# Square sums begun in PSUM and a first tile scaled by an unrefined root, in a streaming-encoder block on eight cores

## The chip, the cores and the metric

The kernel runs on the 8 NeuronCores of one Trainium2 chip as one program per core. The time is the device time of the slowest core in microseconds; a kernel's time is the median of its runs. Engines are named as in the profile: PE is TensorE (PEld its weight loads), DVE is VectorE, ACT is ScalarE, POOL is GpSimd, SP issues DMAs.

## The reference

One layer of a hybrid encoder on a residual stream `h` of 2048 tokens by 1024 features, float32. Cut to what matters here:

```
u = rms_norm(h, g_pre_mix);  z = u @ w_in          # GLU | q | k | v | gates
c = silu(layer_norm(conv31(a * sigmoid(b)), g, b));  y_conv = c @ w_conv_out
y_attn = windowed attention with rotary q, k       @ w_attn_out
y = sig(gA) * y_conv + sig(gB) * y_attn
h = h + rms_norm(y @ w_out, g_post_mix)
gate, val = split(rms_norm(h, g_pre_ffn) @ w_up)
h = h + rms_norm((gelu(conv3(gate)) * val) @ w_down, g_post_ffn)
h = h + (p @ w_ple) * sigmoid(h @ w_ple_gate)
rms_norm(x, g) = x * rsqrt(mean(x * x) + 1e-6) * g
```

## The kernel before

Every core takes 256 tokens with a halo (W = 384 columns for the input part, T = 258 from the residual on) and does the whole layer alone, features on the 128 partitions, tokens along the free axis. D = 1024 is eight tiles (KD_), the conv's 512 are four (NC). A PSUM bank holds one tile `ps[:, b]`.

**Weights** stream through eight slots as blocks of eight 128x128 tiles. SP loads a block into `w_stage`, ScalarE rounds it to float32r `w_hi` (L437 whole, L444 in parts), GpSimd computes the rest `w_lo = w_stage - w_hi` in pieces (L412), and TensorE multiplies hi by hi, hi by lo and lo by hi (L831, L832, L835; L847 where several output tiles share a block; one block is 24 products). Activations are split alike: ScalarE writes the `_hi` tile, VectorE the `_lo` tile. SP reloads a slot when TensorE is done with it. The order on each engine is the order in which the program is written; semaphores join them.

**Norms.** There are five: X (input), LN (conv), POST (after the mix), PRE (ahead of the feed-forward) and PF (after it). ScalarE squares the tiles (`square`, L456), VectorE adds them up (`add_square`, L1182), the last add leaving the sum in SBUF (`ssum`). The first of these adds reads two SBUF tiles; the later ones read the running sum from a PSUM bank (`RUN_BANK`) and a square from SBUF. TensorE multiplies the sum by a matrix of ones (L901, L905, L910), which leaves the total on every partition in bank BC. ScalarE then takes an approximate root (`root`, L460) and its square (L463), and VectorE refines it in three steps (`norm_root`, L1191, L1194, L1196). In POST and PF the eighth square goes to TensorE straight (`sums_of_last`). The sums of PRE are taken by TensorE in the midst of the block that makes the third value tile of the feed-forward (`up(2, ...)`, the sixth block of `w_up`).

**Behind POST** the residual is made tile by tile: VectorE scales a tile by gain and root (`mid_scaled`, L1446), adds `h` (`mid_add`, L1451), ScalarE rounds and squares it (`h_split`, L648, L456), VectorE writes the rest (`h_rest`, L1455), and TensorE starts on `w_up` (L847) as hi and lo of a tile are there. While the root is made, TensorE works on the per-layer embedding (`ple_tiles`, L1049 to L1051; ScalarE evicts it in four pieces, `ple_evict`, L638) and on idle products that keep it busy (`keep_warm`, L893). PF is built alike (`h3_scaled`, `h3_add`, `h3_round`, `h3_rest`) ahead of the gate products of `w_ple_gate`.

**The input part** is a chain on VectorE: sums of X, rotary angles, `norm_root`, the GLU tiles (L1278, L1283, with ScalarE's sigmoid between), taps of the 31-wide conv (L1261, the first of a tile from two SBUF tiles), then the rotary tiles `kT` and `q_block` (L1300 to L1308) with ScalarE's sines and swaps between, for which TensorE waits inside the q, k, v blocks.

Of the kernel before, what the change touches and what calls it, by code (L numbers as in the profile page):

```python
# [123 lines left out]
def build_kernel(nc, x, p, positions, weights, columns, identity, out):  # L124
    with ExitStack() as ctx:
# [86 lines left out]
        ones = sb("ones", [P, P], F32)  # L212
# [41 lines left out]
        PG_BANK = 4, 5, 6, 0, 2, 1, 3, 7  # L254
        H3_BANK = 2, 1, 3
# [60 lines left out]
        def sems(names):  # L316
# [11 lines left out]
        SETUPS = 2  # L328
        x_squared, x_summed, u_hi_ready, u_lo_ready = sems(
# [16 lines left out]
            "y2_out last_out mid_step h_mid u2_hi u2_lo halo_kept")  # L346
        r_post_kept, h_step, h_kept, h3_kept, last_down = sems(
# [80 lines left out]
        def _(act):  # L428
# [29 lines left out]
            def root(kind, at, count, n):  # L458
                act.wait_ge(sums_ready, kind + 1)
                copy(r_row[:, 0:n], bank(at, n), ACT.Abs_reciprocal_sqrt, bias=column("eps"),  # L460
                     scale=1.0 / count).then_inc(row_root, 1)
                act.wait_ge(row_root, kind + 1)
                copy(r_sq[:, 0:n], r_row[:, 0:n], ACT.Square).then_inc(row_square, 1)  # L463

            def warm_root():
                copy(warmed[:, :], ones[:, 0:1], ACT.Abs_reciprocal_sqrt)
# [157 lines left out]
            def out_square(j):  # L624
                if j < KD_ - 1:
                    act.wait_ge(y2_out, j + 1)
# [35 lines left out]
            def down_square(j):  # L662
                if j < KD_ - 1:
                    act.wait_ge(dn_out, j + 1)
# [40 lines left out]
            root(X, X_SUM, D, W)  # L705
# [47 lines left out]
            root(LN, BC, CONV, T)  # L753
# [17 lines left out]
            root(POST, BC, D, T)  # L771
# [11 lines left out]
            root(PRE, BC, D, T)  # L783
# [21 lines left out]
            root(PF, BC, D, OWN)  # L805
# [17 lines left out]
        def _(pe):  # L823
# [62 lines left out]
            def warm_up(n):  # L886
                for _ in range(n):
                    nc.tensor.matmul(bank(GLU_BANK[1][0], W), ones[:, :], warm[:, :], start=True, stop=True)

            def keep_warm(to):  # L890

                for _ in range(5):
                    nc.tensor.matmul(bank(to, P), ones[:, :], ones[:, :], start=True, stop=True)  # L893

            def x_sums():
                pe.wait_ge(x_summed, KD_ - 1)
                nc.tensor.matmul(bank(X_SUM, W), ones[:, :], ssum[:, :], start=True, stop=True).then_inc(sums_ready, 1)

            def token_sums(kind, count):
                pe.wait_ge(added[kind], count - 1)  # L900
                nc.tensor.matmul(bank(BC), ones[:, :], ssum[:, 0:T], start=True, stop=True).then_inc(sums_ready, 1)  # L901

            def sums_but_last(kind, n):
                pe.wait_ge(added[kind], KD_ - 2)
                nc.tensor.matmul(bank(BC, n), ones[:, :], ssum[:, 0:n], start=True, stop=False)  # L905

            def sums_of_last(kind, n):
                pe.wait_ge(squared[kind], KD_)
                last = sq_post[:, KD_ - 1] if kind == POST else sq[:, (KD_ - 1) % 2, 0:n]
                nc.tensor.matmul(bank(BC, n), ones[:, :], last, start=False,  # L910
# [125 lines left out]
            def conv_mean():  # L1036
                pe.wait_ge(ln_summed, NC - 1)
                pe.wait_ge(ao_lo, SUB + 1)
                nc.tensor.matmul(bank(BC), ones[:, :], ssum[:, 0:T], start=True, stop=True).then_inc(mean_ready, 1)

            def ple_tiles(half, between=None):
# [3 lines left out]
                for j in range(4 * half, 4 * half + 4):  # L1045
                    to = ps[:, PLE_BANK[j // 2], ds(OWN * (j % 2), OWN)]
# [83 lines left out]
            attention_outs(0, lambda: token_sums(LN, NC))  # L1130
# [13 lines left out]
            up(2, lambda: token_sums(PRE, KD_))  # L1144
# [18 lines left out]
        def _(dve):  # L1163
# [9 lines left out]
            def add_square(kind, j, n=T):  # L1173

                if j == 0:
                    return
                dve.wait_ge(squared[kind], j + 1)
                if j >= 2:
                    dve.wait_ge(added[kind], j - 1)
# [6 lines left out]
            def norm_root(kind, sums, count, n, there):  # L1186
# [604 lines left out]
```

## Time and profile before

| | us |
|---|---|
| median of three runs | 396.61 (396.53 to 396.80) |
| the profiled execution, whole | 395.82 |
| its span on the slowest core (7) | 394.0 |
| spans of the other cores | 391.2 to 393.0 |
| TensorE busy on core 7 | 380.1 |
| VectorE, ScalarE, GpSimd busy | 234.5, 240.6, 321.0 |

The span runs from the first to the last instruction of a core; the profiled execution's 395.82 us have the launch around it. The rows below are of core 7 unless they say otherwise. A wait is put down to the engine whose signal came last.

### The profile page before, as it was taken

What the parts mean: (1) busy time and instruction counts of PE and PEld (TensorE: products, weight loads), DVE (VectorE), ACT (ScalarE), POOL (GpSimd) and SP (SyncE); (2) the same over time, 40 slices, a digit from 0 to 9 for tenths busy, and PEclk for the clock granted to TensorE, in tenths of its full rate; (3) what the DMA queues carried; (4) which work ended last, traced back from release to release, by engine and by line L of the source; (5) the groups of instructions that cost most, each with busy time, mean ns of one, the idle gap of its engine ahead of it and who ended that gap; (6) DMA issues with size and microseconds to landing.
All of it is one profiled execution on the core that took longest, in us unless ns stands there. A gap on an engine that the chain in (4) does not pass through costs nothing.

```text
span 394.0 us, 7849 instructions; the slowest of 8 cores (391.2 to 394.0 us)
## 1 busy us (share of the span) xinstructions
PE 380.1 (96%) x3051; PEld 371.5 (94%) x3051; DVE 234.5 (60%) x533; ACT 240.6 (61%) x441; POOL 321.0 (81%) x300
## 2 busy tenths in 40 slices
PE   6999979999999999997999999999999999999996
PEld 3989969999999999997999999999999999999996
DVE  1399998998988643499456777755553002111942
ACT  3677596799597844781645655666666234447741
POOL 1777897579999796996369999999999798699950
PEclk9899999999999999999899999999999999999999
DMA  7997543445356656546366565655555565566111
GB/s 188 320 305 215 162 160 109 158 150 157 127 160 167 209 167 204 166 136 185 107 167 205 171 201 171 192 182 177 198 166 206 168 201 175 198 174 199 69 42 67
DMA packets 20340, 67.75 MB, mean 172 GB/s; under 512 B 2384, under 2 KB 3792, under 8 KB 20304
## 3 DMA queue, kind: packets, MB, share of 16 engines
q1 hardware_dynamic: 18432, 64.63, 52.5%
q10 hardware_dynamic: 1872, 2.63, 2.3%
q8 instruction: 24, 0.39, 0.5%
q14 instruction: 12, 0.10, 0.1%
HBM read 66.20 MB, written 1.05 MB: 171 GB/s over the span
## 4 chain that ended last, share of the span: by engine, by line
PE 79%; DVE 11%; DMA 4%; ACT 3%; issue 2%; SPq 0%; DVEq 0%; ACTq 0%
PE ps L831 16%; PE ps L835 16%; PE ps L832 16%; PE ps L847 14%; DMA w_stage<-in_weights 4%; PE ps L1082 3%; PE ps L1083 3%; PE ps L1081 3%; DVE ps L1261 2%; DVE ps L1182 2%; PE ps L1032 1%; PE ps L1011 1%; PE ps L1027 1%; PE ps L1005 1%; PE ps L1004 1%
## 5 line engine op out<-in xcount | busy, mean ns | idle before, releaser
L412 POOL TENSOR_TENSOR w_lo<-w_stage,w_hi 128x512 fp32r<-128x512 f32 (+1 forms) x294 | 319.0, 1126 | 58.2 <-ACT w_hi L437 46.9
L437 ACT ACTIVATE w_hi<-w_stage 128x1024 fp32r<-128x1024 f32 x114 | 115.9, 1051 | 34.5 <-PE ps L847 18.4
L831 PE MATMUL ps<-y_hi,w_hi 128*128 128x258 f32 (+1 forms) x384 | 94.4, 283 | 0.0
L832 PE MATMUL ps<-y_lo,w_hi 128*128 128x258 f32 (+1 forms) x384 | 94.3, 283 | 0.0
L831 PEld LDWEIGHTS ps<-y_hi,w_hi 128*128 128x128 f32 x384 | 73.1, 190 | 0.1
L832 PEld LDWEIGHTS ps<-y_lo,w_hi 128*128 128x128 f32 x384 | 72.7, 189 | 0.1
L835 PE MATMUL ps<-y_hi,w_lo 128*128 128x258 f32 (+1 forms) x384 | 54.2, 284 | 0.0
L835 PEld LDWEIGHTS ps<-y_hi,w_lo 128*128 128x128 f32 x384 | 49.9, 191 | 0.0
L831 PE MATMUL ps<-u_hi,w_hi 128*128 128x258 f32 (+1 forms) x176 | 45.6, 293 | 2.9 <-DVE q_block L1308 1.6
L1261 DVE SCALAR_TENSOR_TENSOR ps<-conv_in,col,ps 128x258 f32<-128x258 f32 x112 | 46.6, 483 | 0.1
L832 PE MATMUL ps<-u_lo,w_hi 128*128 128x258 f32 (+1 forms) x176 | 44.4, 286 | 0.0
L831 PEld LDWEIGHTS ps<-u_hi,w_hi 128*128 128x128 f32 x176 | 33.1, 188 | 4.6 <-DVE q_block L1308 1.8
L832 PEld LDWEIGHTS ps<-u_lo,w_hi 128*128 128x128 f32 x176 | 33.1, 188 | 0.0
L1434 DVE COPY acc<-ps 128x256 f32<-128x256 f32 x7 | 2.9, 420 | 43.9 <-PE ps L847 28.4
L1474 DVE SCALAR_TENSOR_TENSOR g_conv<-ps,col,g_conv 128x256 f32<-128x256 f32 x22 | 10.7, 484 | 26.5 <-ACT g_conv L653 26.5
L835 PE MATMUL ps<-u_hi,w_lo 128*128 128x258 f32 (+1 forms) x176 | 25.4, 286 | 0.0
L1082 PE MATMUL ps<-f_lo,w_hi 128*128 128x256 f32 x88 | 24.8, 281 | 0.0
L1083 PE MATMUL ps<-f_hi,w_lo 128*128 128x256 f32 x88 | 24.7, 281 | 0.0
L1081 PE MATMUL ps<-f_hi,w_hi 128*128 128x256 f32 x88 | 24.6, 280 | 0.0
L835 PEld LDWEIGHTS ps<-u_hi,w_lo 128*128 128x128 f32 x176 | 23.2, 188 | 0.0
L656 ACT ACTIVATE g_act<-g_conv 128x256 f32<-128x256 f32 x22 | 9.2, 419 | 22.5 <-DVE g_conv L1477 22.5
L653 ACT ACTIVATE g_conv<-ps,col 128x256 f32<-128x256 f32 x22 | 12.2, 557 | 7.4 <-DVE ps L1472 7.4
(224 smaller groups left out, 718.8 us busy)
## 6 DMA issues: line engine op xcount, KB each, us to landing
w_stage<-in_weights SPq DMA_DIRECT2D x120, 512.0 KB, 3.7
x_win<-in_x ACTq DMA_DIRECT2D x4, 384.0 KB, 10.4
w_stage<-in_weights SPq DMA_DIRECT2D x4, 256.0 KB, 7.6
out_h<-x_win ACTq DMA_DIRECT2D x8, 128.0 KB, 1.9
p_feat<-in_p SPq DMA_DIRECT2D x1, 256.0 KB, 16.3
pos_i<-in_positions SPq DMA_DIRECT2D x1, 192.0 KB, 14.2
col<-in_columns SPq DMA_DIRECT2D x1, 132.0 KB, 14.5
ident<-in_identity SPq DMA_DIRECT2D x1, 64.0 KB, 16.8
```

The lines of the kernel that those rows point to most:

```text
L412: last = nc.gpsimd.tensor_tensor(w_lo[:, slot, part], w_stage[:, slot, part], w_hi[:, slot, part].bitcast(F32), ALU.subtract)
L437: copy(w_hi[:, n % SLOTS], w_stage[:, n % SLOTS], ACT.Copy).then_inc(hi_ready["act"], 1)
L653: copy(g_conv[:, t % 2], ps[:, up_bank(t)[0], REACH:T], ACT.Identity, bias=column("ffn_b", t), scale=column("ffn_w", FTAPS * t + 2)).then_ ...
L831: nc.tensor.matmul(to, w_hi[:, slot, k], hi[:, k, cols], start=(k == 0), stop=False)
L832: nc.tensor.matmul(to, w_hi[:, slot, k], lo[:, k, cols], start=False, stop=False)
L835: last = nc.tensor.matmul(to, w_lo[:, slot, k], hi[:, k, cols], start=False, stop=(k == 7))
L847: return nc.tensor.matmul(bank(banks[o], width), w[:, (n0 + i) % SLOTS, k % per_block * n + o], x[:, k, cols[o]], start=start, stop=stop)
L1081: nc.tensor.matmul(to, w_hi[:, slot, at % 8], f_hi[:, k], start=(k == 0), stop=False)
L1082: nc.tensor.matmul(to, w_hi[:, slot, at % 8], f_lo[:, k], start=False, stop=False)
L1083: last = nc.tensor.matmul(to, w_lo[:, slot, at % 8], f_hi[:, k], start=False, stop=(k == NF - 1))
L1261: V.scalar_tensor_tensor(dst, src, column("conv_w", t + j * TAPS), old, ALU.mult, ALU.add).then_inc(conv_tap, 1)
L1474: V.scalar_tensor_tensor(g_conv[:, n], gate[:, 1:1 + OWN], column("ffn_w", FTAPS * t + 1), g_conv[:, n], ALU.mult, ALU.add).then_inc(tap1_ ...
```

## The change

*Scale in the matrix.* The matrix of ones becomes `half_d`, filled with -0.5/D, and for LN `half_conv`, filled with -0.5/CONV, written by a memset of VectorE behind the other two, for which TensorE waits before the conv's mean. The totals then come out as -0.5 times the mean. ScalarE takes the root with scale -2.0, and VectorE's first step (multiply and add, L1191) falls away: one `scalar_tensor_tensor` does the rest of it together with the second step, in all five norms.

*Running sums.* ScalarE writes one square of each of LN, POST, PRE and PF into the running sum's PSUM bank, and every add reads that bank. It is square 0 in LN, POST and PF and square 7 in PRE (`RUN_FROM`). For it ScalarE waits until that bank is free: in POST and PF for the second tile's copy, in PRE for `h_rest` of tile 6.

*Tile 0 of POST and PF* stays in the PSUM bank in which TensorE left it. VectorE scales it by gain and ScalarE's unrefined root into `sq[:, 0]` ahead of the refining step, multiplies by the refinement after it and adds `h`, and only then finishes the root for the other tiles. Banks are renumbered for this.

*ScalarE's order.* The second and the fourth eviction of `ple` move behind tile 0's rounding. The rounding of the sixth block of `w_up`, done whole ahead of tile 0 before, is done in quarters behind tiles 1 to 4; the next block follows in halves behind tiles 5 and 6, and the two after it behind tile 7.

On VectorE, from the last add of POST to the rest of tile 1, before:

```order
L1182 TENSOR_TENSOR ssum<-ps,sq_post 128x258
L1191 TENSOR_SCALAR ps<-ps 128x258
L1194 TENSOR_TENSOR ps<-ps,r_sq 128x258
L1196 SCALAR_TENSOR_TENSOR ps<-ps,r_row 128x258
L1446 SCALAR_TENSOR_TENSOR ps<-acc,col,ps 128x258
L1451 TENSOR_TENSOR ps<-x_win,ps 128x258
L1446 SCALAR_TENSOR_TENSOR ps<-acc,col,ps 128x258
L1451 TENSOR_TENSOR ps<-x_win,ps 128x258
L1455 SCALAR_TENSOR_TENSOR y_lo<-ps,col,y_hi 128x258
L1446 SCALAR_TENSOR_TENSOR ps<-acc,col,ps 128x258
L1451 TENSOR_TENSOR ps<-x_win,ps 128x258
L1455 SCALAR_TENSOR_TENSOR y_lo<-ps,col,y_hi 128x258
```

and in the changed kernel:

```order
L1196 TENSOR_TENSOR ssum<-ps,sq_post 128x258
L1456 SCALAR_TENSOR_TENSOR sq<-ps,col,r_row 128x258
L1208 SCALAR_TENSOR_TENSOR ps<-ps,r_sq 128x258
L1461 SCALAR_TENSOR_TENSOR ps<-ps,sq 128x258
L1490 TENSOR_TENSOR ps<-x_win,ps 128x258
L1212 SCALAR_TENSOR_TENSOR ps<-ps,r_row 128x258
L1485 SCALAR_TENSOR_TENSOR ps<-acc,col,ps 128x258
L1490 TENSOR_TENSOR ps<-x_win,ps 128x258
L1494 SCALAR_TENSOR_TENSOR y_lo<-ps,col,y_hi 128x258
L1485 SCALAR_TENSOR_TENSOR ps<-acc,col,ps 128x258
L1490 TENSOR_TENSOR ps<-x_win,ps 128x258
L1494 SCALAR_TENSOR_TENSOR y_lo<-ps,col,y_hi 128x258
```

Tile 0's add stands fourth behind the sum where it stood fifth; the rest of tile 1 (the last row) stands eleventh in both.

On VectorE, the adds of PRE (`r_x` here is the kept root of POST), before and then in the changed kernel:

```order
L1632 COPY r_x<-ps 128x258
L1182 TENSOR_TENSOR ps<-sq_pre 128x258
L1182 TENSOR_TENSOR ps<-ps,sq_pre 128x258 x5
L1182 TENSOR_TENSOR ssum<-ps,sq_pre 128x258
L1191 TENSOR_SCALAR ps<-ps 128x258
L1194 TENSOR_TENSOR ps<-ps,r_sq 128x258
L1196 SCALAR_TENSOR_TENSOR r_pre<-ps,r_row 128x258
```

```order
L1671 COPY r_x<-ps 128x258
L1196 TENSOR_TENSOR ps<-ps,sq_pre 128x258 x6
L1196 TENSOR_TENSOR ssum<-ps,sq_pre 128x258
L1208 SCALAR_TENSOR_TENSOR ps<-ps,r_sq 128x258
L1212 SCALAR_TENSOR_TENSOR r_pre<-ps,r_row 128x258
```

There are seven adds in both; the one without a PSUM operand is gone, and one step of the root.

The diff, cut to what is spoken of:

```diff
-        RUN_BANK = {LN: 6, POST: 2, PRE: 6, PF: 4}
-        LAST_ADDED = {LN: NC - 1, POST: KD_ - 2, PRE: KD_ - 1, PF: KD_ - 2}
-        MID_BANK = 6, 5, 4
-        WO_BANK = 2, 3, 6, 7, 0, 1, 4, 5
-        PLE_BANK = 6, 4, 6, 0
+        RUN_BANK = {LN: 6, POST: 3, PRE: 6, PF: 5}
+        RUN_FROM = {LN: 0, POST: 0, PRE: KD_ - 1, PF: 0}
+        LAST_ADDED = {LN: NC - 1, POST: KD_ - 2, PRE: KD_ - 2, PF: KD_ - 2}
+        MID_BANK = 6, 4, 5
+        WO_BANK = 6, 3, 2, 7, 0, 1, 4, 5
+        PLE_BANK = 4, 5, 6, 0
...
-                if slots is sq and j >= 2:
-                    act.wait_ge(added[kind], j - 1)
-                copy(slots[:, j if slots is not sq else j % 2, 0:n], src, ACT.Square).then_inc(squared[kind], 1)
+                if slots is sq and j >= 3:
+                    act.wait_ge(added[kind], j - 2)
+                to = bank(RUN_BANK[kind], n) if j == RUN_FROM[kind] else slots[:, j if slots is not sq else j % 2, 0:n]
+                copy(to, src, ACT.Square).then_inc(squared[kind], 1)
...
-                     scale=1.0 / count).then_inc(row_root, 1)
+                     scale=-2.0).then_inc(row_root, 1)
...
-                    act.wait_ge(y2_out, j + 1)
+                    act.wait_ge(y2_out, max(j, 1) + 1)
...
+                if j == RUN_FROM[PRE]:
+                    act.wait_ge(u2_lo, j)
...
             ple_evict(0)
-            round_blocks(B_UP + LEAD)
-            ple_evict(1)
             for j in range(KD_):
                 h_split(j)
-                if 1 <= j < 5:
-                    round_part(B_UP + LEAD, j - 1, 4)
-                elif 6 <= j:
-                    round_part(B_UP + LEAD + 1, j - 6, 2)
+                if j == 0:
+                    ple_evict(1)
+                elif j < 5:
+                    round_part(B_UP + LEAD - 1, j - 1, 4)
+                elif j < 7:
+                    round_part(B_UP + LEAD, j - 5, 2)
+            round_blocks(B_UP + 1 + LEAD + 1)
...
             ple_evict(2)
-            ple_evict(3)
             for j in range(KD_):
                 h3_round(j)
+                if j == 0:
+                    ple_evict(3)
...
+                    if j == 2:
+                        pe.wait_ge(last_out, 1)
...
-                V.tensor_tensor(ssum[:, 0:n] if j == LAST_ADDED[kind] else running,
-                                slots[:, 0, 0:n] if j == 1 else running,
+                V.tensor_tensor(ssum[:, 0:n] if j == LAST_ADDED[kind] else running, running,
...
+                if scale_first is not None:
+                    scale_first()
                 step = bank(sums, n)
-                V.tensor_scalar(step, step, -0.5 / count, -0.5 * EPS, ALU.mult, ALU.add).then_inc(row_step, 1)
-                dve.wait_ge(row_step, 2 * kind + 1)
                 dve.wait_ge(row_square, kind + 1)
-                V.tensor_tensor(step, step, r_sq[:, 0:n], ALU.mult).then_inc(row_step, 1)
-                dve.wait_ge(row_step, 2 * kind + 2)
+                V.scalar_tensor_tensor(step, step, -0.5 * EPS, r_sq[:, 0:n], ALU.add, ALU.mult).then_inc(row_step, 1)
+                dve.wait_ge(row_step, kind + 1)
+                if first is not None:
+                    first()
...
+            def mid_scale_first():
+                dve.wait_ge(y2_out, 1)
+                V.scalar_tensor_tensor(first_part[:, 0:T], h_new(0), column("g_post_mix", 0), r_row[:, 0:T],
+                                       ALU.mult, ALU.mult).then_inc(part_scaled, 1)
+
+            def mid_first():
+                dve.wait_ge(part_scaled, 1)
+                V.scalar_tensor_tensor(h_new(0), bank(BC), 1.5, first_part[:, 0:T], ALU.add, ALU.mult).then_inc(mid_step, 1)
+                mid_add(0)
...
-            V.memset(ones[:, :], 1.0).then_inc(setup, 1)
+            V.memset(half_d[:, :], -0.5 / D).then_inc(setup, 1)
             V.memset(warm[:, :], 0.0).then_inc(setup, 1)
+            V.memset(half_conv[:, :], -0.5 / CONV).then_inc(conv_setup, 1)
```

## Rows read from the trace of the kernel before

**Rows 1.** The page: busy us, share of the span, instructions, by engine.

```profile
PE 380.1 (96%) x3051; PEld 371.5 (94%) x3051; DVE 234.5 (60%) x533; ACT 240.6 (61%) x441; POOL 321.0 (81%) x300
```

**Rows 2.** TensorE's waits: line, for whom, us in total, times, longest.

```profile
PE ps L901 <- DVE ssum L1182: 2.2, 1, 2.2
PE ps L831 <- DVE q_block L1308: 1.6, 1, 1.6
...
PE ps L831 <- DVE kT L1305: 1.3, 1, 1.3
```

**Rows 3.** The cores: span and mean granted TensorE clock.

```profile
core 1: 392.8 us, clock 0.993
...
core 7: 394.0 us, clock 0.991
```

**Rows 4.** VectorE's timeline, input part: start, us, line, out<-in, count, [idle before].

```profile
27.50 0.57 DVE L1191 TENSOR_SCALAR ps<-ps 128x384 f32<-128x384 f32 x1
28.10 0.57 DVE L1194 TENSOR_TENSOR ps<-ps,r_sq 128x384 f32<-128x384 f32 x1
...
37.21 1.27 DVE L1261 SCALAR_TENSOR_TENSOR ps<-conv_in,col,conv_acc 128x258 f32<-128x258 f32 x1
```

**Rows 5.** GpSimd's timeline, two runs of back-to-back instructions.

```profile
36.90 10.21 POOL L412 TENSOR_TENSOR w_lo<-w_stage,w_hi 128x512 fp32r<-128x512 f32 x8 [0.63 <-ACT w_hi L437]
...
153.99 29.72 POOL L412 TENSOR_TENSOR w_lo<-w_stage,w_hi 128x512 fp32r<-128x512 f32 x36 [3.07 <-ACT w_hi L437]
```

**Rows 6.** VectorE's timeline, 163 to 187 us.

```profile
165.48 0.43 DVE L1191 TENSOR_SCALAR ps<-ps 128x258 f32<-128x258 f32 x1 [2.33 <-ACT r_row L460]
165.95 0.43 DVE L1194 TENSOR_TENSOR ps<-ps,r_sq 128x258 f32<-128x258 f32 x1
...
169.59 0.43 DVE L1451 TENSOR_TENSOR ps<-x_win,ps 128x258 f32<-128x258 f32 x1
169.93 0.48 DVE L1455 SCALAR_TENSOR_TENSOR y_lo<-ps,col,y_hi 128x258 fp32r<-128x258 f32 x1
...
177.85 6.16 DVE L1182 TENSOR_TENSOR ps<-sq_pre 128x258 f32<-128x258 f32 x1
184.11 2.59 DVE L1182 TENSOR_TENSOR ps<-ps,sq_pre 128x258 f32<-128x258 f32 x5
```

**Rows 7.** TensorE's timeline on core 7.

```profile
170.46 0.75 PE L847 MATMUL ps<-y_lo,w_hi 128*128 128x258 f32 x4
...
184.82 0.28 PE L832 MATMUL ps<-y_lo,w_hi 128*128 128x256 f32 x1
187.29 1.23 PE L901 MATMUL ps<-ssum,ones 128*128 128x258 f32 x2 [2.19 <-DVE ssum L1182]
...
190.75 0.28 PE L831 MATMUL ps<-y_hi,w_hi 128*128 128x258 f32 x1
...
366.77 0.71 PE L847 MATMUL ps<-y_hi,w_hi 128*128 128x256 f32 x4
```

**Rows 8.** Busy us by engine in a stretch, then granted clock, DMA share, GB/s.

```profile
187.20:190.60 3.40, 3.31 (x13) 3.13 (x14) 1.33 (x4) 0.96 (x3) 0.00 (x0) 0.50 0.00 0
```

**Rows 9.** TensorE's timeline on core 1.

```profile
185.02 0.28 PE L831 MATMUL ps<-y_hi,w_hi 128*128 128x256 f32 x1
185.14 0.28 PE L832 MATMUL ps<-y_lo,w_hi 128*128 128x256 f32 x1
187.59 0.70 PE L901 MATMUL ps<-ssum,ones 128*128 128x258 f32 x2 [2.17 <-DVE ssum L1182]
...
189.55 0.28 PE L831 MATMUL ps<-y_hi,w_hi 128*128 128x258 f32 x1
```

**Rows 10.** ScalarE's timeline on core 7.

```profile
173.20 0.42 ACT L444 ACTIVATE w_hi<-w_stage 128x256 fp32r<-128x256 f32 x1
...
188.55 0.48 ACT L460 ACTIVATE r_row<-ps,col 128x258 f32<-128x258 f32 x1 [10.01 <-PE ps L901]
...
365.74 0.60 ACT L638 ACTIVATE ple<-ps 128x512 f32<-128x512 f32 x1 [0.81 <-PE ps L1051]
```

More of the change, by code:

```diff
@@ L211, in build_kernel @@
         ident = sb("ident", [P, P], F32)
-        ones = sb("ones", [P, P], F32)
+        half_d = sb("half_d", [P, P], F32)
+        half_conv = sb("half_conv", [P, P], F32)
         col = sb("col", [P, NCOL], F32)
@@ L328, in build_kernel @@
         SETUPS = 2
+        conv_setup = sem("conv_setup")
         x_squared, x_summed, u_hi_ready, u_lo_ready = sems(
@@ L465, in warm_root @@
             def warm_root():
-                copy(warmed[:, :], ones[:, 0:1], ACT.Abs_reciprocal_sqrt)
+                copy(warmed[:, :], half_d[:, 0:1], ACT.Abs_reciprocal_sqrt)
             def x_tiles(k):
@@ L704, in _ @@
             act.wait_ge(const_loaded, 16)
-            root(X, X_SUM, D, W)
+            root(X, X_SUM, W)
             for j in range(NC):
@@ L752, in _ @@
             warm_root()
-            root(LN, BC, CONV, T)
+            root(LN, BC, T)
             for j in range(NC):
@@ L804, in _ @@
                 down_square(j)
-            root(PF, BC, D, OWN)
+            root(PF, BC, OWN)
             ple_evict(2)
-            ple_evict(3)
             for j in range(KD_):
                 h3_round(j)
+                if j == 0:
+                    ple_evict(3)
                 if j % 2:
@@ L909, in sums_of_last @@
                 last = sq_post[:, KD_ - 1] if kind == POST else sq[:, (KD_ - 1) % 2, 0:n]
-                nc.tensor.matmul(bank(BC, n), ones[:, :], last, start=False,
+                nc.tensor.matmul(bank(BC, n), half_d[:, :], last, start=False,
                                  stop=True).then_inc(sums_ready, 1)
@@ L1036, in conv_mean @@
             def conv_mean():
+                pe.wait_ge(conv_setup, 1)
                 pe.wait_ge(ln_summed, NC - 1)
                 pe.wait_ge(ao_lo, SUB + 1)
-                nc.tensor.matmul(bank(BC), ones[:, :], ssum[:, 0:T], start=True, stop=True).then_inc(mean_ready, 1)
+                nc.tensor.matmul(bank(BC), half_conv[:, :], ssum[:, 0:T], start=True, stop=True).then_inc(mean_ready, 1)
             def ple_tiles(half, between=None):
@@ L1129, in _ @@
             gate_b_block(KD_ - 1, conv_mean)
-            attention_outs(0, lambda: token_sums(LN, NC))
+            attention_outs(0, lambda: token_sums(LN, NC, half_conv))
             for i in range(1, KD_ // 2):
@@ L1434, in down_copy, with h3_scale_first, h3_first @@
                 V.tensor_copy(acc[:, j, 0:OWN], bank(DN_BANK[j], OWN)).then_inc(dn_out, 1)
+            first_part = sq[:, 0]
+            def mid_scale_first():
[6 more added lines that the diff above has]
+                mid_add(0)
+            def h3_scale_first():
+                dve.wait_ge(dn_out, 1)
+                V.scalar_tensor_tensor(first_part[:, 0:OWN], h3_new(0), column("g_post_ffn", 0), r_row[:, 0:OWN],
+                                       ALU.mult, ALU.mult).then_inc(part_scaled, 1)
+            def h3_first():
+                dve.wait_ge(part_scaled, 2)
+                V.scalar_tensor_tensor(h3_new(0), bank(BC, OWN), 1.5, first_part[:, 0:OWN], ALU.add,
+                                       ALU.mult).then_inc(h3_step, 1)
+                h3_add(0)
             def mid_scaled(j):
@@ L1443, in mid_scaled @@
                     dve.wait_ge(last_out, 1)
-                if j in (0, 2):
-                    dve.wait_ge(ple_out, 1 + j // 2)
+                if j < 3:
+                    dve.wait_ge(ple_out, j)
                 V.scalar_tensor_tensor(h_new(j), acc[:, j], column("g_post_mix", j), bank(BC),
@@ L1624, in _ @@
                     add_square(POST, j - 3)
-            norm_root(POST, BC, D, T, bank(BC))
-            for j in range(KD_):
+            norm_root(POST, BC, T, bank(BC), mid_scale_first, mid_first)
+            for j in range(1, KD_):
                 mid_scaled(j)
                 mid_add(j)
-                if j:
-                    h_rest(j - 1)
+                h_rest(j - 1)
             h_rest(KD_ - 1)
@@ L1635, in _ @@
                 add_square(PRE, j)
-            norm_root(PRE, BC, D, T, r_pre[:, :])
+            norm_root(PRE, BC, T, r_pre[:, :])
             dve.wait_ge(halo_kept, 1)
@@ L1646, in _ @@
                 add_square(PF, j, OWN)
-            norm_root(PF, BC, D, OWN, bank(BC, OWN))
-            for j in range(KD_):
+            norm_root(PF, BC, OWN, bank(BC, OWN), h3_scale_first, h3_first)
+            for j in range(1, KD_):
                 h3_scaled(j)
                 h3_add(j)
-                if j:
-                    h3_rest(j - 1)
+                h3_rest(j - 1)
             h3_rest(KD_ - 1)
```

44 lines of the change are left out of this document (23 added, 21 removed).

## The prediction

> **What bounds the kernel now.** I read the busy table of the page first: TensorE is busy 96% of the span [rows 1], so only what makes it wait, or run slowly, can be given back. The list of its waits comes next. Past the start it has three of any size [rows 2]: 1.3 and 1.6 us for rotary results of VectorE (kT, q_block) ahead of the attention part, and 2.2 us for `ssum`, the square sum ahead of the feed-forward part. All three are waits for VectorE. Only a VectorE instruction on the way to one of them is worth anything. The cores then matter, since the slowest sets the time: core 7 spans 394.0 us, core 1 392.8 us [rows 3].
>
> The third wait is read from three timelines. VectorE's shows the first of seven adds of squares, the one with both operands in SBUF, taking 6.16 us from 177.85, where the five behind it take 2.59 us together [rows 6]. GpSimd's run of 36 instructions, which began at 153.99, ends at 183.71 [rows 5]; the slow add ends 0.30 us later. TensorE starts its last product at 184.82, then nothing until the seventh add is done and the sums start at 187.29, and the next block only at 190.75 [rows 7]. In that stretch core 7's granted clock is 0.50, the 1.2 GHz level [rows 8], after 2.2 us of idling. Core 1 idles as long, but does sums and rest of the block in 1.96 us (187.59 to 189.55) against core 7's 3.46 [rows 7, 9]: it kept the higher level.
>
> **The change, part by part.** *Input norm.* One of three VectorE steps goes. A step costs 0.60 us there (27.50 to 28.10, [rows 4]). It heads the chain of VectorE and ScalarE that ends at kT and q_block, and both waits of TensorE there are longer than 0.60. So -0.60. The chain holds taps with two SBUF operands, such as the one at 37.21 that took 1.27 us [rows 4] inside GpSimd's run of eight (36.90 to 47.11, 1.28 us each, [rows 5]). An arrival 0.60 earlier could wait for the same end of a GpSimd instruction, or catch the one before: bounds 0 and -1.6, the longer wait. I take 0.60, because GpSimd's run waits for roundings that ScalarE does behind sigmoids of this same chain, so both sides move together.
>
> *Conv norm.* A step and a contended add go, but TensorE waits for nobody between the rotary results and the slow sum [rows 2]: 0. Its new wait for `half_conv` is met by a memset some 115 us earlier, ahead of VectorE's first wait: 0.
>
> *Post-mix norm.* Eleven VectorE instructions stand before y_lo of tile 1 in both kernels: three steps and eight of the tiles before; scaling, step, tile 0's product and add, the root, and six of the tiles now. Tile 0 comes a place earlier, tile 1 does not, and TensorE waits for tile 1: its products with y_lo start at 170.46, as that instruction (169.93, 0.48 long) ends [rows 6, 7]. What differs is the links. An instruction that needs the one ahead starts 0.47 us after it (165.48 to 165.95), one that doesn't 0.34 (169.59 to 169.93) [rows 6]. One more link is free now: 0.13 us. The last norm is built alike: 0.13. Bounds 0 and 0.5 each, the second if tile 0 set the pace. There the fourth eviction of `ple` moves behind tile 0's rounding and copy, and TensorE waits for it before the gate products. It ran from 365.74 for 0.60 us [rows 10], and the first product was at 366.77 [rows 7]. Tile 0's rounding comes half a microsecond earlier and the eviction a microsecond later, so it ends about where that product starts: 0, and at most 0.6 lost if ScalarE is late.
>
> *Norm ahead of the feed-forward part.* All seven adds now read PSUM, so each costs what the five cost, 2.59 / 5 = 0.52. Begun at 177.85 they end at about 181.5. TensorE asks just behind 184.82, so the wait is gone with 3 us to spare. At the full clock the sums and the rest of the block took core 1 1.96 us; with 0.12 for an ordinary step (185.02 to 185.14, [rows 9]) the stretch from the last product to the next block is 2.08. It was 4.41 on core 1 (185.14 to 189.55) and 5.93 on core 7 (184.82 to 190.75) [rows 7, 9]. Gain: 2.33 and 3.85, the difference being the clock. Next due is the root, wanted by TensorE in the second block behind: ScalarE took it 1.26 us after the sums began (188.55, [rows 10]) and two steps follow, so it is there a block ahead.
>
> By the Trainium skill (SBUF — State Buffer, "SBUF: two separate sides") VectorE with two SBUF inputs and GpSimd take turns at a shared port pair, a whole instruction at a time, and the loser waits out that one instruction. The tap agrees with this, the add, which lasts to the end of the whole run, does not; by the rule the gain of this part would be the first rival's.
>
> *ScalarE's roundings.* One whole block's rounding leaves the place ahead of tile 0 and is done in quarters behind tiles 1 to 4; each later one slips a place. Queued behind are GpSimd's `w_lo` of those blocks. The quarters are in the queue already (0.42 us at 173.20, [rows 10]), so that block is ready near 173.6. GpSimd needs 4 pieces of 0.83 us (29.72 / 36, [rows 5]), so to 176.9; TensorE opens the block of the slow sums only after 183 [rows 7]. Cover some 6 us: 0, and a block's 3.3 us if it were gone. ScalarE then idles 10.01 us before the root [rows 10], so nothing behind it slips. The first post-mix square now waits for the second copy: about 0.4 us for ScalarE and for GpSimd's run, under the same cover. No DMA and no SP instruction moves; slots come free with TensorE's blocks, as before.
>
> **Sum.** Core 7: 0.60 + 0.13 + 3.85 + 0.13 = 4.71, to 389.3. Core 1: 0.60 + 0.13 + 2.33 + 0.13 = 3.19, to 389.6. The slowest falls from 394.0 to 389.6: 4.4 us. The profiled execution took 395.82, so 391.4; the median, 396.61, lies 0.79 above it, so **392.2 us**. It rests on the slowest core of an ordinary execution having had the low clock, as here; if not, 3.2 us come off, 393.4. With the first and the two small terms at zero as well it is 396.61 - 2.33 = 394.3. With 1.6 for the first term it is 391.2.
>
> **The rivals.**
> *Most of the 6 us is not the operands'.* A two-SBUF instruction waits for one GpSimd instruction, as the tap did: 1.27 us against 0.52 for an add with a PSUM operand, so 0.75 lost [rows 4, 6]. The other 5 us of the first add have another cause, which holds whichever add comes first until GpSimd's run is over. For it: the tap, inside a run too, was let in [rows 4, 5]. Against: nothing else of that add differs from the five behind it, if these came after the run [rows 6]. Then 0.75 comes back of the third wait, with 0.6 and 0.26 elsewhere: 396.61 - 1.6 = 395.0, and 395.8 if nothing comes back there. (This is what the Trainium skill's rule above would give.)
>
> *The hold moves to a tap: slower.* Two-SBUF taps remain on the path in the input stage. If the one at 37.21, arriving 0.6 us earlier, is held as the add was, to 0.30 behind the run's end at 47.11 [rows 5], it ends 8.9 us later than now (37.21 + 1.27 = 38.48). The chain to kT and q_block has no slack, as TensorE waits for it already [rows 2], so 392.2 + 8.9 = 401.1. It decides from the point where GpSimd starts its next instruction without letting VectorE in. For: it was seen once, for 6 us. Against: the taps there got in, and both engines move together.
>
> *The first norm's step is worth nothing*: 392.8, inside the range.
>
> **How the numbers follow.** Forecast (391.2 to 394.3): 0.80. First rival: 0.08, of which 0.06 by the 0.2% (0.8 us) or more that a measurement of this kernel can tell from no change. Held tap: 0.05. Elsewhere 0.07: 0.03 better than the range or little worse, 0.01 at no change, 0.03 slower by a late rounding or eviction that costs TensorE its clock. Faster: 0.80 + 0.06 + 0.03 = 0.89; same 0.02 + 0.01 = 0.03; slower 0.05 + 0.03 = 0.08. The range is the forecast's own, which leaves 0.20 out.
>
> **What would show it.** Right: seven adds of about 0.43 us, complete by about 181; no wait of TensorE for `ssum`; granted clock 1.0 there on all cores; the wait for kT down to 0.7 us, with that for q_block still at 1.6 since TensorE reaches it earlier; the products with y_lo of tile 1 about 0.1 us earlier against the sums of their norm; spans of the cores closer together. Wrong: a first add still microseconds long; a tap that lasts 2 us or more; a wait of TensorE for `w_lo`, for `ple` or for `r_pre`; or the gap gone with another of the same length behind it.

## The result, and the profile after

The changed kernel takes **391.21 us** (390.8 to 391.21) against 396.61 (395.58 to 396.8): a ratio of 0.9877, 95% interval 0.9855 to 0.9898. The medians differ by 5.4 us, the ratio stands for 4.9; forecast were 4.4, to 392.2, so the time lies 1.0 below the forecast, at the very end of its range (391.2). Two of the changed kernel's five runs (406.9 and 407.27 us), one of the other's five (407.68) and all three of b_early_break below (413.6 to 414.7) had cores at a lower granted clock; ranges and ratios leave such runs out, while the two medians count them and are 390.97 and 396.57 without them. The profiled execution took 390.8 us. Its cores, as in [rows 3]:

```profile
core 1: 388.7 us, clock 0.996
...
core 5: 389.0 us, clock 0.996
...
core 7: 388.2 us, clock 0.996
```

TensorE's waits on core 5, now the slowest, against [rows 2]: the one for `ssum` ahead of the feed-forward part is off the list (the `ssum` that is left is the first norm's). The wait for kT went from 1.3 to 0.7, that for q_block stayed at 1.6.

```profile
PE ps L841 <- DVE q_block L1324: 1.6, 1, 1.6
...
PE ps L907 <- DVE ssum L1230: 0.9, 1, 0.9
PE ps L841 <- DVE kT L1321: 0.7, 1, 0.7
```

The place of the third wait is shown next, in VectorE's, GpSimd's and TensorE's timelines of core 5. Against [rows 6] the add of 6.16 us is gone: six adds take 3.11 us, and the seventh ends at 180.56. Against [rows 5] GpSimd's run is cut in two at 172.76, where it waited 0.21 us for a rounding. Against [rows 7] the sums start 0.12 us behind the last product.

```profile
176.58 0.42 DVE L1671 COPY r_x<-ps 128x258 f32<-128x258 f32 x1
176.91 3.11 DVE L1196 TENSOR_TENSOR ps<-ps,sq_pre 128x258 f32<-128x258 f32 x6
180.13 0.43 DVE L1196 TENSOR_TENSOR ssum<-ps,sq_pre 128x258 f32<-128x258 f32 x1
...
172.76 10.60 POOL L416 TENSOR_TENSOR w_lo<-w_stage,w_hi 128x256 fp32r<-128x256 f32 x12 [0.21 <-ACT w_hi L448]
...
183.87 0.28 PE L842 MATMUL ps<-y_lo,w_hi 128*128 128x256 f32 x1
183.99 0.60 PE L911 MATMUL ps<-ssum,half_d 128*128 128x258 f32 x2
184.24 0.47 PE L841 MATMUL ps<-y_hi,w_hi 128*128 128x256 f32 x1
```

The granted clock there is 1.00, against 0.50 in [rows 8] (busy us by engine, then clock, DMA share, GB/s):

```profile
184.00:185.70 1.70, 1.70 (x15) 1.64 (x14) 0.00 (x1) 0.90 (x2) 0.00 (x0) 1.00 0.75 277
```

The span can be cut at the products that read `ssum`, one pair for each norm and one for the conv's mean. The start takes 22.9 to 25.5 us, depending on the core. Behind it most cores agree to some hundredths in each stage (the exceptions are the clock, and the cores told of under a_steps), so a stage shows what medians don't. The slowest core of either execution, in us:

| stage | core 7 before | core 5 after | difference | forecast |
|---|---|---|---|---|
| start to sums of X | 25.20 | 25.28 | +0.08 | 0 |
| to the conv's mean | 89.68 | 89.06 | -0.62 | -0.60 |
| to the sums of POST, past LN's | 48.95 | 48.76 | -0.19 | 0 |
| to the last product ahead of PRE's sums | 20.99 | 20.78 | -0.21 | -0.13 |
| to the next block | 5.94 | 1.98 | -3.96 | -3.85 |
| to the sums of PF | 171.11 | 171.10 | -0.01 | 0 |
| to the end | 32.17 | 32.02 | -0.15 | -0.13 |
| span | 394.03 | 388.97 | -5.06 | -4.71 |

### The profile page after: what moved, and what is told of

Read it like the earlier page. It is cut to its first block, busy times and chain, and to the rows that moved or that the text cites. A ratio compares the mean times of both kernels' runs of the same rounds, so it can differ in the third digit from the quotient of the medians.

```text
span 389.0 us, 7844 instructions; the slowest of 8 cores (386.7 to 389.0 us)
## 1 busy us (share of the span) xinstructions
PE 378.1 (97%) x3051; PEld 369.9 (95%) x3051; DVE 225.3 (58%) x531; ACT 240.5 (62%) x441; POOL 320.3 (82%) x300
## 4 chain that ended last, share of the span: by engine, by line
PE 83%; DVE 8%; DMA 4%; ACT 3%; issue 1%; SPq 0%; DVEq 0%; ACTq 0%
PE ps L857 17%; PE ps L841 16%; PE ps L842 16%; PE ps L845 16%; DMA w_stage<-in_weights 4%; PE ps L1095 3%; PE ps L1096 3%; PE ps L1094 3%; DVE ps L1277 2%; PE ps L1042 1%; PE ps L1037 1%; PE ps L1021 1%; PE ps L1015 1%; PE ps L1014 1%; PE ps L1038 1%
```

## The experiments

Three bear on what the 6 us add needs. The text calls a run of GpSimd unbroken while each instruction follows the one before at once. When a VectorE instruction arrives in such a run, the instructions that the run has already done, without the one that is running, are said to be behind it.

**PRE's sum from two SBUF tiles again, in the changed kernel (a_pre_sbuf).**

```
-                if j == RUN_FROM[kind]:
+                if j == 0:
...
-                V.tensor_tensor(ssum[:, 0:n] if j == LAST_ADDED[kind] else running, running,
+                V.tensor_tensor(ssum[:, 0:n] if j == LAST_ADDED[kind] else running,
+                                slots[:, 0, 0:n] if kind == PRE and j == 1 else running,
```

> The changed kernel with one part undone: the sum of squares ahead of the feed-forward part (PRE) starts again from two SBUF tiles. Theory 1 (the two SBUF operands, held to the end of GpSimd's run): the first add starts near 176.9 and ends about 0.3 us behind the end of GpSimd's run (183.4 in the changed kernel), so near 183.7; six adds of 0.54 follow, TensorE starts the sums near 186.9 where it asks at about 183.9: a gap of 3.0 us comes back, and 1.5 more on cores whose clock falls in it; 2.9 to 4.4 us slower than the changed kernel. Theory 2 (a two-SBUF instruction loses one GpSimd instruction, the rest of the 6 us of the kernel before had another cause): the first add lasts at most 1.5 us, the sums are done near 181.7, no gap, time as the changed kernel.

Measured: 390.92 us, ratio 0.989 (0.987 to 0.991) to the kernel before: as fast as the changed kernel. The add took 0.43 us on all eight cores, shown here on core 5 with GpSimd's run around it:

```profile
175.73 0.43 DVE L1196 TENSOR_TENSOR ps<-sq_pre 128x258 f32<-128x258 f32 x1
176.26 2.59 DVE L1196 TENSOR_TENSOR ps<-ps,sq_pre 128x258 f32<-128x258 f32 x5
...
171.58 10.85 POOL L416 TENSOR_TENSOR w_lo<-w_stage,w_hi 128x256 fp32r<-128x256 f32 x12 [0.20 <-ACT w_hi L448]
```

Theory 1, on which the prediction's largest term stands, fails here: two SBUF operands inside a GpSimd run are not enough. Two readings are left: the add came 0.03 us ahead of a GpSimd instruction (on the eight cores 0.01 to 0.04) and slipped in, or the run matters, which is 10.85 us long here and 29.72 in [rows 5].

**PRE's sum begun in PSUM alone, in the kernel before (b_pre_psum).**

```
+                to = bank(RUN_BANK[kind], n) if (kind, j) == (PRE, KD_ - 1) else slots[...]
...
-                                slots[:, 0, 0:n] if j == 1 else running,
+                                slots[:, 0, 0:n] if j == 1 and kind != PRE else running,
```

> The kernel before with this one part of the change alone: the eighth square of PRE goes into the running sum's bank and all seven adds read that bank. Theory 1: seven adds of 0.43 each, 0.54 apart, the gap between the last product and the sums is gone and with it any low clock there; per core 2.4 us less from last product to next block, 3.9 on cores that had the low clock, so the median falls by 2.4 to 3.9 us, most of the change's 4.9. Theory 2 (another cause holds whichever add comes first until GpSimd's run is over): the first add is still about 6 us long and the time falls by 0.75 us at most.

Measured: 392.47, ratio 0.9923 (0.9905 to 0.9942), 3.0 us faster. GpSimd's run is the old one, unbroken, and the adds lose nothing to it:

```profile
153.29 29.72 POOL L412 TENSOR_TENSOR w_lo<-w_stage,w_hi 128x512 fp32r<-128x512 f32 x36 [3.08 <-ACT w_hi L437]
...
177.16 3.12 DVE L1186 TENSOR_TENSOR ps<-ps,sq_pre 128x258 f32<-128x258 f32 x6
```

So the operand alone is a full cure (last product to next block 1.98 on every core), and theory 2 falls.

**ScalarE's new order alone (b_act_order).**

```
             ple_evict(0)
-            round_blocks(B_UP + LEAD)
-            ple_evict(1)
             for j in range(KD_):
                 h_split(j)
-                if 1 <= j < 5:
-                    round_part(B_UP + LEAD, j - 1, 4)
-                elif 6 <= j:
-                    round_part(B_UP + LEAD + 1, j - 6, 2)
+                if j == 0:
+                    ple_evict(1)
+                elif j < 5:
+                    round_part(B_UP + LEAD - 1, j - 1, 4)
+                elif j < 7:
+                    round_part(B_UP + LEAD, j - 5, 2)
+            round_blocks(B_UP + 1 + LEAD + 1)
```

> The kernel before with ScalarE's new order behind POST alone: the sixth block of the up projection is rounded in quarters behind tiles 1 to 4, the next in halves, ple's second eviction behind tile 0. PRE's first add still reads two SBUF tiles. Theory A (what holds that add is a GpSimd run that has gone on unbroken for some 30 instructions; the new order starves GpSimd for 0.2 us near 172.8 and so breaks the run): the add comes some 7 instructions into a new run and gets in within one of them, 0.4 to 1.0 us long; TensorE's gap is gone and the median falls by 2.4 to 3.9 us, as with the sum begun in PSUM. Theory B (the add in the changed kernel with two SBUF tiles got in only because it came 0.03 us ahead of the start of a GpSimd instruction): the add is held to the end of the run again, about 6 us, and the time is that of the kernel before.

Measured: 391.87, ratio 0.9916 (0.9899 to 0.9933). The order alone takes TensorE's gap away as well (1.98 on every core), with the add still reading two SBUF tiles:

```profile
176.18 0.43 DVE L1183 TENSOR_TENSOR ps<-sq_pre 128x258 f32<-128x258 f32 x1
...
172.03 10.86 POOL L412 TENSOR_TENSOR w_lo<-w_stage,w_hi 128x256 fp32r<-128x256 f32 x12 [0.77 <-ACT w_hi L444]
```

Again it came just ahead of a GpSimd instruction, so this alone doesn't choose between the two readings. It also costs: POST's stage is 21.15 against 20.99 before, as VectorE's scaling of tile 2 now waits for `ple`'s second eviction.

Four more, all on the kernel before, move the run against the add. **A later add (b_late)** copies the root a second time ahead of the add:

```
+            V.tensor_copy(spare[:, :], bank(BC))
             V.tensor_copy(r_post, bank(BC)).then_inc(r_post_kept, 1)
```

> The kernel before with a second copy of the root into a spare tile ahead of PRE's adds, so that the first add (two SBUF tiles) comes 0.34 us later in GpSimd's rhythm: about 0.2 us into a 0.75 us instruction in place of 0.58 us. Theory 1a (once GpSimd runs back to back, it lets no such add in): the add still ends 0.3 us behind the end of GpSimd's run, 5.8 us long. Theory 1b (it is the arrival late in a GpSimd instruction that loses the turn): the add ends with that instruction or the next, 0.8 to 1.6 us long, and the gap of TensorE shrinks from 2.4 us to nothing.

**Wider pieces (b_wide)**:

```
-            TILES_AT_ONCE = {n: 2 for n in (0, 1, *range(B_AT, B_WO), *range(B_UP, B_UP + 7), *range(B_PG, NB))}
+            TILES_AT_ONCE = {n: 2 for n in (0, 1, *range(B_AT, B_WO), *range(B_PG, NB))}
```

> The kernel before with GpSimd's remainders of the first seven blocks of the up projection in two pieces of 128x512 in place of four of 128x256, as in most other blocks. Theory 1a (a run lets no add in, whatever its pieces): the first add of PRE still lasts to 0.3 us behind the run's end, which comes 1 to 2 us earlier as two pieces take 2.5 us and four 2.8: add of 4 to 5 us. Theory 1c (short pieces close the gap between GpSimd's instructions, long ones leave it, as the taps and the later adds of two SBUF tiles got in between long pieces): the add is 1.3 to 1.6 us long and TensorE's gap is gone.

**One pause (b_break)**:

```
+                if n == B_UP + LEAD:
+                    pool.wait_ge(u2_lo, KD_ - 1)
                 per_piece = TILES_AT_ONCE.get(n, 4)
```

> The kernel before with one pause of GpSimd: ahead of the seventh block of the up projection it waits for the seventh y_lo tile, some 0.9 us (from 175.9 to 176.7 on core 7). All instructions keep their widths and order. Theory A (the age of the unbroken run decides): PRE's first add, one or two instructions into the new run, is let in within one instruction, 0.5 to 0.9 us long, the gap of TensorE is gone, 2.4 to 3.9 us less. Theory C (the stretch, or 128x256 pieces there, decides): the add is held to the end of the run, which now comes 0.9 us later, so it lasts about 7 us and the kernel is 0.9 us slower.

**One earlier pause (b_early_break)**:

```
+                if n == B_UP + 2:
+                    pool.wait_ge(row_square, POST + 1)
                 per_piece = TILES_AT_ONCE.get(n, 4)
```

> The kernel before with one pause of GpSimd again, now earlier: ahead of the third block of the up projection it waits for the square of POST's root, about 1.1 us at 163.9. PRE's first add then comes some 17 instructions into the unbroken run, where 26 and more held it and 1 to 8 did not. Theory A1 (any pause behind the last exchange with VectorE is enough, or the bound lies above 17): the add is let in within one or two instructions, 0.4 to 1.0 us, no gap of TensorE, 2.4 to 3.9 us less. Theory A2 (the bound lies between 8 and 17): the add is held to the end of the run, 5 to 7 us, and the time is that of the kernel before.

Measured, each on core 5: the add, and the run of GpSimd that it fell into. b_late (397.06 us), then b_wide (392.75), b_break (391.81) and b_early_break, whose time is not compared:

```profile
177.90 5.82 DVE L1183 TENSOR_TENSOR ps<-sq_pre 128x258 f32<-128x258 f32 x1
...
153.71 29.72 POOL L413 TENSOR_TENSOR w_lo<-w_stage,w_hi 128x512 fp32r<-128x512 f32 x36 [3.07 <-ACT w_hi L438]
```

```profile
176.56 1.41 DVE L1182 TENSOR_TENSOR ps<-sq_pre 128x258 f32<-128x258 f32 x1
...
176.38 5.22 POOL L412 TENSOR_TENSOR w_lo<-w_stage,w_hi 128x512 fp32r<-128x512 f32 x4 [0.95 <-ACT w_hi L444]
```

```profile
176.91 0.72 DVE L1184 TENSOR_TENSOR ps<-sq_pre 128x258 f32<-128x258 f32 x1
177.73 2.59 DVE L1184 TENSOR_TENSOR ps<-ps,sq_pre 128x258 f32<-128x258 f32 x5
...
175.89 8.00 POOL L414 TENSOR_TENSOR w_lo<-w_stage,w_hi 128x256 fp32r<-128x256 f32 x8 [0.92 <-DVE y_lo L1457]
```

```profile
175.98 7.37 DVE L1184 TENSOR_TENSOR ps<-sq_pre 128x258 f32<-128x258 f32 x1
...
164.11 18.93 POOL L414 TENSOR_TENSOR w_lo<-w_stage,w_hi 128x256 fp32r<-128x256 f32 x24 [1.19 <-ACT r_sq L465]
```

In b_late the run began at 153.71 and the add is held to 183.72, 0.29 us behind its end (183.43), though it came early in a GpSimd instruction (0.18 us into it, against 0.58 on core 7 before): it isn't the moment of arrival inside an instruction. In b_wide GpSimd, faster with wide pieces, had caught up with ScalarE and waited 0.95 us; the add came in the first instruction of a new run and lost that one. b_break has the old widths and order and only 0.92 us of rest at 174.97: the add takes 0.72 us, the five that follow keep their 2.59, and the kernel is 3.7 us faster, in one run, than the 395.48 beside it. So widths don't decide, and the add fared as theory A had it. The earlier pause fared as theory A2 had it: with 17 instructions behind it the add is held to the end again (183.35, run 183.04), on all eight cores. These runs put the bound for this add somewhere between 5 instructions behind (b_act_order, where it came just ahead of a GpSimd instruction) and 17. That the age of the run is all that counts is not shown, and a hold in a_steps below speaks against it.

**The three steps of the root again (a_steps)**, in the changed kernel:

```
-                V.scalar_tensor_tensor(step, step, -0.5 * EPS, r_sq[:, 0:n], ALU.add, ALU.mult).then_inc(row_step, 1)
+                V.tensor_scalar(step, step, 1.0, -0.5 * EPS, ALU.mult, ALU.add).then_inc(row_step, 1)
...
+                V.tensor_tensor(step, step, r_sq[:, 0:n], ALU.mult).then_inc(row_step, 1)
```

> The changed kernel with the norm's fused step split in two again (add, then multiply by the square of the root), in all five norms. By stages: from the sums of X to the conv's mean 0.60 us longer (89.08 to 89.68) on cores where TensorE waited for that sum; conv norm 0; from the sums of POST to the last product ahead of PRE's sums 0.4 longer (one VectorE instruction of 0.43 more ahead of tiles 0 and 1); PRE 0; behind the sums of PF 0.4 longer. In all 1.4 us. A rival for X: the wait for the keys is set by ScalarE's swap and not by VectorE's chain, then X is 0 and the sum 0.8.

Measured by stages: X to the mean 89.67 to 89.70 on four cores and 88.99 to 89.19 on the other four (changed kernel 89.06 to 89.10 on seven, 88.98 on one); POST 21.25 (20.78); PF 32.51 (32.06); LN and PRE as they were. So the step is worth 0.60 where TensorE waits for the sum of X; where TensorE comes late to it, VectorE gets ahead by as much and the step is worth nothing. The kernel before has both kinds: 89.65 to 89.70 on six cores, whose sums of X start at most 0.10 us behind `ssum`, and 89.02 and 89.25 on two, whose sums start 0.90 and 0.49 behind it. POST and PF give 0.47 and 0.45.

One stage of this run has an exception that bears on the hold. From the block behind PRE to the sums of PF seven cores take 171.10 us and core 0 takes 172.76. There a scaling of the feed-forward part with two SBUF tiles (`keep_h`) was held to 0.28 us behind the end of GpSimd's run, with 7 instructions behind it:

```profile
209.12 6.41 DVE L1504 SCALAR_TENSOR_TENSOR silu_odd<-acc,col,r_x 128x256 f32<-128x256 f32 x1
...
200.20 15.06 POOL L416 TENSOR_TENSOR w_lo<-w_stage,w_hi 128x512 fp32r<-128x512 f32 x12 [3.60 <-ACT w_hi L441]
```

On the other seven cores the same instruction, with 7 behind it too, took about 1.4 us. So PRE's add is not the only instruction that can be held, and the count alone does not decide. Core 0 was the slowest of the run (390.7 us); the run's 392.49 us contain these 1.66, so only the other stages are compared.

**Tile 0 like the others (a_tile0)**, in the changed kernel:

```
-            norm_root(POST, BC, T, bank(BC), mid_scale_first, mid_first)
-            for j in range(1, KD_):
+            norm_root(POST, BC, T, bank(BC))
+            for j in range(KD_):
```

(the same for PF)

> The changed kernel without the special treatment of tile 0 in POST and PF: the root is finished first and tile 0 is scaled by it like the other tiles. By the prediction's counting the rest of tile 1 comes one link (0.13 us) later: POST's stretch 20.79 to about 20.9, PF's 32.05 to 32.2. A rival: tile 0, now some 0.5 us later, sets the pace: 0.3 to 0.5 longer in each. Another: with one VectorE instruction less ahead of tile 1 it is 0.3 shorter.

Measured: POST 21.17, PF 32.44, 0.39 and 0.38 longer than in the changed kernel: the first rival's size, not the 0.13 of the counting by links. VectorE's timeline on core 5 shows why:

```profile
163.49 0.43 DVE L1208 SCALAR_TENSOR_TENSOR ps<-ps,r_sq 128x258 f32<-128x258 f32 x1 [2.82 <-ACT r_sq L469]
163.96 0.43 DVE L1212 SCALAR_TENSOR_TENSOR ps<-ps,r_row 128x258 f32<-128x258 f32 x1
...
166.21 0.49 DVE L1494 SCALAR_TENSOR_TENSOR y_lo<-ps,col,y_hi 128x258 fp32r<-128x258 f32 x1
166.77 0.49 DVE L1485 SCALAR_TENSOR_TENSOR ps<-acc,col,ps 128x258 f32<-128x258 f32 x1
```

The fused step waits for ScalarE's square of the root. In the kernel before the first of the three steps ran under that square, so in POST fusing alone wins next to nothing (21.17 here, 21.15 in b_act_order, which has the same order of ScalarE and the three steps); it is the scaling of tile 0 by the unrefined root that fills the place. And without tile 0's head start `ple`'s eviction, moved behind its rounding, makes the scaling of tile 2 start 0.56 us behind the rest of tile 0, where 0.40 is the pace (167.74 to 168.14 in the changed kernel).

**Towards a faster version (a_rope, a_rope2, a_rope3).** The wait for q_block that is left has three taps of VectorE in front of it. a_rope moves them; a_rope2 also moves ScalarE's roundings and first taps behind the last swaps; a_rope3 also puts the keys' swap ahead of two roundings:

```
             for j in range(PAIRS + 1):
                 rope(j)
-                taps(3 if j < PAIRS - 1 else 0)
+                taps({0: 3, 2: 6}.get(j, 0))
```

then, for a_rope2 (VectorE's taps {0: 3, 2: 3, 4: 2}) and, with the lines that name NC and j != 1, for a_rope3 (taps {0: 4, 2: 5, 4: 2}, three of the four ahead of the keys among them):

```
-                round_blocks(B_GLU + 2 * j + SLOTS)
+                if j < NC - 1:
+                    round_blocks(B_GLU + 2 * j + SLOTS)
             for j in range(PAIRS + 1):
                 rope_swap(j)
-                round_blocks(B_QKV + j + LEAD)
-                if j in (2, 3):
-                    first_tap(j)
+                if j != 1 and j != 3:
+                    round_blocks(B_QKV + j + LEAD)
+            first_tap(2)
+            first_tap(3)
             value_rows()
```

> The changed kernel, with three taps of VectorE moved from between the second and the third rotary tile to behind the third. TensorE waits 1.6 us for the third tile (q_block), whose VectorE part starts at 55.81 behind those taps (three of 0.39 us) while ScalarE's swap for it is done at 54.51. Theory 1 (those taps set it): q_block ends near 55.9, the wait falls by 1.2 us and the time by 1.2. Theory 2 (VectorE is busy 95% in the attention and gate part, and the taps have to be done before the conv's mean): what is won at q_block is lost ahead of the mean, where VectorE has 0.9 us to spare, and the time falls by 0 to 0.9 us.

> The changed kernel with VectorE's taps kept out of the way of the rotary tiles, and with ScalarE's fourth and fifth swap ahead of the two first taps and one rounding that stood between them. With the first move alone the wait for q_block fell by 1.2 us, but 0.7 came back as a wait of the transposes for v_feat, since the fifth swap ended at 59.8 on ScalarE behind that rounding and tap. Theory 1: both waits are gone, the stretch from the sums of X to the conv's mean falls from 89.08 (changed kernel) to about 87.9 and the time by 1.2 us. Theory 2: the taps put off make VectorE late for the conv's mean, and the stretch stays at 88.3 or above.

> The version with the free rotary tiles, and besides it ScalarE's first swap (of the keys) ahead of the two roundings that stood before it, its third swap ahead of the one behind the second, and VectorE's key tile ahead of three of the taps. TensorE still waited 0.8 us for kT and 0.6 for q_block (starts 0.94 and 0.74 apart where 0.12 is the pace). Theory 1 (those roundings set both): kT comes near 49.3 where TensorE asks at 50.5, and q_block 0.3 us behind TensorE: the stretch to the conv's mean falls from 87.91 to 86.8 and the time by 0.8 to 1.2 us. Theory 2 (the two roundings put off by 1.9 us make GpSimd's remainders late for the value block): a wait for w_lo takes their place and the stretch stays at 87.5 or above.

Measured: 390.24, 390.03 and **389.2 us**; ratios to the kernel before 0.9868, 0.9856 and 0.9826 (0.9806 to 0.9846). X to the mean: 88.60, 87.91 and 87.44, where the changed kernel has 89.08. a_rope won 1.2 at q_block, but the stage only 0.5: a wait of 0.5 us now stands ahead of the transposes of `v_feat`, not at the conv's mean as theory 2 had it. a_rope2 has all of its 1.2. a_rope3 won 0.5 of its 0.8 to 1.2: the wait for kT is gone, and one ahead of the transposes (L933) is back, for which the view names no releaser. On core 5:

```profile
PE ps L843 <- DVE q_block L1326: 0.4, 1, 0.4
PE ps L933 <- issue: 0.3, 1, 0.3
```

a_rope3 beats both kernels; against the changed one its stage is 1.5 to 1.7 us shorter on every core, and the intervals of the two ratios don't meet.

## Why the prediction was right, and where it wasn't

*Input norm, -0.60*: right in size (-0.62), and so was what follows it: kT's wait 0.7, q_block's still 1.6. What the step missed is that it holds only on cores where TensorE waits for the sum of X. The slowest core of either execution was one of those.

*Conv norm, 0*: wrong by 0.19. The step read that "TensorE waits for nobody" there off the list of waits. The list leaves out short waits, and a busy engine's records overlap. TensorE's timeline, core 7 before and after, tells it by starts (start, us, line):

```profile
118.42 0.28 PE L1004 MATMUL ps<-ca_hi,w_hi 128*128 128x258 f32 x1
118.54 0.28 PE L1005 MATMUL ps<-ca_lo,w_hi 128*128 128x258 f32 x1
118.75 0.70 PE L901 MATMUL ps<-ssum,ones 128*128 128x258 f32 x2
119.10 0.47 PE L1011 MATMUL ps<-ca_hi,w_lo 128*128 128x258 f32 x1
```

```profile
117.22 0.28 PE L1015 MATMUL ps<-ca_lo,w_hi 128*128 128x258 f32 x1
117.34 0.60 PE L911 MATMUL ps<-ssum,half_conv 128*128 128x258 f32 x2
117.59 0.47 PE L1021 MATMUL ps<-ca_hi,w_lo 128*128 128x258 f32 x1
```

Products start 0.12 apart, the sums 0.21 behind the last one: 0.09 of waiting, and the two sums took 0.35 to the next product where 0.25 is their time without a wait. Together 0.19. LN's first add took 0.77 us on core 7 before and 0.42 after; a_steps, which splits LN's step again and keeps its new add, leaves the stage as short, so it is not the step; the add is what else changed on that path.

*Post-mix and last norm, -0.13 each*: -0.21 and -0.15. Right that both kernels have the same count ahead of tile 1; but the working by links left out that the first of the old steps lay under ScalarE's square, so that the sizes came near by luck. a_steps and a_tile0 show what that hides: undoing the fusion costs 0.47, undoing tile 0's way 0.39, both together brought 0.21.

*Norm ahead of the feed-forward part, -3.85 and -2.33*: -3.96 and, on cores without the low clock, -2.45 (4.43 to 1.98). Mis-sized by 0.1 for the same reason as LN: sums that TensorE doesn't wait for are 0.1 shorter. The cause was half told. That the operands are needed is shown by b_pre_psum; that two SBUF operands inside a run suffice is not so (a_pre_sbuf). The add was held with 17 and more instructions of the run behind it, and not with 0 to 5; what decides between is not shown.

*ScalarE's roundings, 0*: no loss, as forecast, but for a reason that the step did not see. The order alone costs 0.16 in POST (b_act_order), of which VectorE's timeline shows nothing once tile 0 is early; and it makes GpSimd wait once (0.21 us here, 0.77 alone), which breaks the run and is a second full cure of the same 2.4 to 3.9 us. Either part takes the gap away without the other, so in the changed kernel the gain does not hang on the new operand, to which the prediction gave all of it. The gains of the two parts do not add: 3.0 and 3.3 us alone, by their ratios, and 4.9 for all of the change.

*The total*: the slowest core spans 389.0 and not 389.6, and the median lies 0.41 above the profiled execution and not 0.79, as it did before: together the 1.0 us by which the forecast was too high. The slowest core's span also depends on its start, which varies by 2.4 us between the cores and which no term of the forecast moves. That 391.21 is still inside the range, by 0.01 us, is luck.

*The rivals.* "A two-SBUF instruction waits for one GpSimd instruction" is true of short runs (b_break: 0.72), but the other 5 us do not hold whichever add comes first (b_pre_psum). By the Trainium skill (SBUF — State Buffer, "SBUF: two separate sides") whoever starts first has the shared pair for its whole instruction and the other waits that out. Nearly all arrivals with up to 8 instructions behind agree; the add held for 5.8 to 7.4 us over five to seven instructions does not, and the measurement decides. The tap of the second rival was not held: of the taps with two SBUF tiles only two fall into a run, with 0 and 3 instructions behind them, and they took at most 1.31 us in every execution. That a hold can turn up at another instruction did happen, once, on core 0 of a_steps.

## What to carry to other kernels

A VectorE instruction with two SBUF operands that meets a long unbroken stretch of GpSimd can cost the whole rest of that stretch, not one instruction; begin running sums in PSUM, which here lost nothing to GpSimd, or let GpSimd wait once shortly ahead of the spot (one line, 3.7 us here, in one run). Look at all cores, as one of them can be held where the others are not. Read waits of a busy TensorE by the distance of starts, not by the list of waits alone. And before a fused step is priced, look whether the step that it saves ran under another engine's work.

## What the runs showed of the hardware

The hold goes with the age of GpSimd's run, but not by a fixed count. In the 14 profiled executions, on all eight cores, 1644 VectorE instructions with two SBUF operands began inside a run that had two or more instructions still to come. Of these 1619, all with 0 to 8 behind them, were let in after the running instruction or the next and took at most 1.72 us. The other 25 were held to the end of the run: all 24 with 17, 30 or 31 behind, which are PRE's add, and one of the 113 with 7 behind, on core 0 of a_steps. No case lay between 9 and 16. Whether it is the count, the time (up to 10.4 us at 8 behind, 11.9 at 17) or something else that decides stays open; the one hold at 7, after 8.9 us, says that neither does it alone. TensorE's gap of 2.45 us, the same on all cores, was followed by the low clock on three of eight in the execution before (0, 6 and 7), which cost each 1.5 us; with the gap gone the stretch takes 1.98 us on every core, and its granted clock is 1.00.
